# Attention units taken two heads at a time and spread between the gates of the branch merge

**Trace summary.** How to read it: one execution, slowest core, us unless ns; L and a number is a source line. 1 busy time by engine, 2 the same in 40 slices (tenths; PEclk the granted TensorE clock), 3 DMA queues, 4 the chain that set the end, 5 groups by cost and what they waited for, 6 DMA issues and landing times.

```text
span 2598.3 us, 28097 instructions
## 1 busy us (share of the span) xinstructions
PE 2339.5 (90%) x11760; PEld 1342.7 (52%) x11760; DVE 747.9 (29%) x1431; ACT 443.8 (17%) x729; POOL 425.6 (16%) x356
## 2 busy tenths in 40 slices
PE   5889998999999998699869899988999999959994
PEld 2746666655555554333347466756555555533332
DVE  1554434621111111211137444255111111131113
ACT  2221122420000002111031111234000000131112
POOL 0012202510000000255300222044000000015540
PEclk9899999999999998799979999999999999979996
DMA  7110001033233221858451000000322212157863
GB/s 301 70 47 19 31 19 39 1 122 122 92 143 118 93 81 49 312 209 298 163 227 65 33 17 33 31 11 25 138 89 105 113 74 97 48 229 260 314 215 133
DMA packets 56908, 297.94 MB, mean 115 GB/s; under 512 B 20048, under 2 KB 22352, under 8 KB 31184
## 3 DMA queue, kind: packets, MB, share of 16 engines
q1 hardware_dynamic: 22464, 158.34, 15.9%
q0 software_dynamic: 30528, 124.85, 13.1%
q10 hardware_dynamic: 3792, 12.96, 1.3%
HBM read 398.83 MB, written 30.41 MB: 165 GB/s over the span
## 4 chain that ended last, share of the span: by engine, by line
PE 85%; DVE 6%; ACT 3%; DMA 3%; POOL 1%; issue 1%; ACTq 0%; POOLq 0%; SPq 0%; DVEq 0%
PE ps L637 31%; PE ps L598 11%; PE ps L934 9%; PE ps L648 8%; PE ps L962 5%; PE ps L727 3%; PE ps L766 3%; PE ps L855 3%; PE ps L625 2%; PE ps L590 2%; PE ps L839 2%; PE ps L828 2%; ACT h_sb L1046 1%; PE ps L918 1%; DVE scr_sb L1321 1%
## 5 line engine op out<-in xcount | busy, mean ns | idle before, releaser
L637 PE MATMUL ps<-h_sb,ring_sb 128*128 128x512 f32 (+1 forms) x2880 | 810.4, 438 | 12.7 <-DVE scr_sb L1321 12.7
L637 PEld LDWEIGHTS ps<-h_sb,ring_sb 128*128 128x128 f32 x2880 | 443.7, 191 | 383.6 <-issue 347.7
L648 PE MATMUL ps<-ring_sb,h_sb 128*128 128x256 f32 (+1 forms) x960 | 203.6, 376 | 30.4 <-ACT h_sb L1046 25.4
L648 PEld LDWEIGHTS ps<-ring_sb,h_sb 128*128 128x128 f32 x960 | 176.7, 198 | 55.1 <-ACT h_sb L1046 25.8
L1321 DVE TENSOR_TENSOR scr_sb<-ps,scr_sb 128x640 f32<-128x640 f32 x48 | 39.6, 825 | 522.7 <-PE ps L598 522.7
L1721 POOL DMA_INDIRECT fm_sb<-w_gu,weight_row_sb x18 | 18.5, 1028 | 1014.2 <-issue 517.3
L1779 POOL TENSOR_SCALAR scr_sb<-scr_sb,rinv_sb 128x640 f32<-128x640 f32 (+3 forms) x80 | 114.8, 1436 | 274.2 <-DVE rinv_sb L1587 273.9
L598 PE MATMUL ps<-fm_sb,scr_sb 128*128 128x512 f32 (+1 forms) x512 | 148.9, 434 | 0.0
L1089 ACT ACTIVATE scr_sb<-ps 128x640 f32<-128x640 f32 x64 | 45.1, 704 | 602.4 <-PE ps L637 602.4
L598 PE MATMUL ps<-big_sb,ring_sb 128*128 128x512 f32 (+1 forms) x512 | 138.9, 434 | 3.1 <-DVE big_sb L1323 3.1
L934 PE MATMUL ps<-big_sb,h_sb 128*64 128x512 f32 x288 | 130.5, 607 | 6.4 <-DMA lpa_sb<-w_gu,weight_row_sb 6.4
(11 more groups left out here) (245 smaller groups left out, 2683.0 us busy)
## 6 DMA issues: line engine op xcount, KB each, us to landing
ring_sb<-ws SPq DMA_DIRECT2D x112, 1024.0 KB, 6.6
scr_sb<-wb SPq DMA_DIRECT2D x16, 512.0 KB, 4.9
fm_sb<-y_keep SPq DMA_DIRECT2D x8, 1024.0 KB, 7.9
lpa_sb<-lpa ACTq DMA_DIRECT2D x2, 2562.0 KB, 8.6
h_keep<-big_sb SPq DMA_DIRECT2D x10, 512.0 KB, 3.0
ring_sb<-w_gu SPq DMA_DIRECT2D x2, 2048.0 KB, 8.2
tmr_sb<-xT ACTq DMA_DIRECT2D x1, 2560.0 KB, 19.7
tmr_sb<-xT SPq DMA_DIRECT2D x1, 2560.0 KB, 11.9
```

Of the source, the lines that this page charges most:

```text
L637: mm = pe.matmul(dst[:, lo:hi_], w[:, k, :], h[:, k, lo:hi_], start=(k == 0), stop=(k == KT - 1))
L648: mm = pe.matmul(dst[:, (i - i0) * wide:(i - i0 + 1) * wide], h[:, k, i * P:(i + 1) * P], w[:, k, :], start=(k == 0), stop=(k == KT - 1))
```

**Timings so far.**

| what | us |
|---|---|
| median of 3 runs (lowest, highest) | 2596.02 (2593.02, 2598.72) |
| the profiled execution: its time, its span | 2600.08, 2598.3 |
| TensorE busy in the span | 2339.5 (90%) |
| VectorE, ScalarE, GpSimd busy | 747.9, 443.8, 425.6 |
| attention of layer 0, of layer 1 (first score to first gate) | 118.63, 116.42 |
| merge of layer 0, of layer 1 | 400.55, 392.79 |

**Computes.**

```python
parts, mods = pre_mix(x, c, lw)              # adaLN RMSNorm, then h @ w_in, split
a_out, _ = hgrn_mixer(hq, hi, hff, hfb, hog, lw['lb'], lw['hgrn_onorm_g'], s_hgrn)
b_out = na_latent(q, k, v, ck_na, cv_na, lw['na_rpb'])         # 4 heads: 512 latent + 128 context keys
c_out = chunk_mlp(mu, mv, lw['smlp_ws'], lw['smlp_b'])
d_out = swa_latent(rope_2d(sq), rope_2d(sk), sv, ck_swa, cv_swa, lw['swa_sink'])  # 4 heads, band of 3x128 keys
# na_latent / swa_latent: softmax(q k^T / 8 + bias) v ; context tokens read context keys only
def merge_branches(branches, gates, w_branch, w_out):
    br = jnp.stack(branches, axis=2)
    proj = jnp.einsum('blnc,ncd->blnd', br, w_branch)
    g = jax.nn.sigmoid(gates.reshape(*gates.shape[:2], N_BRANCH, D_MODEL))
    return jnp.sum(g * proj, axis=2) @ w_out
```

**Modification.** Attention now works on 20 units per layer, `ATT_PAIRS`: the same tile of two heads at once. The two heads sit on partitions 0 to 63 and 64 to 127 of the same tiles; their score products use different halves of the array's rows and different PSUM banks, and their value products write different halves of the partitions of one bank. The 32 gate and projection jobs of the merge are put in a new order, `MERGE_ORDER`: branches A and C of all blocks first (their inputs do not come from attention), then B and D. The first 17 of them, with the `ada` and `adat` jobs behind each, are put into the attention steps: one in each step whose unit is latent, none in the four steps of context units, and one in the step after the last unit. In a step TensorE issues the scores of unit u, the 512-column products of the gate, the turns of unit u-1, the rest of the jobs, and the values of unit u-1. A gate or projection now has its 512 latent columns and its 128 context columns in separate banks (`wide_of`, `narrow_of`) and separate loops; sigmoid and multiply are two instructions each. `wb` is cut into pieces of four jobs and loaded once branch A is done.

```diff
-ATT_UNITS = [(b, h, i) for b in ("na", "swa") for h in range(HEADS) for i in range(TILES)]
+ATT_PAIRS = [(b, a, i) for b in ("na", "swa") for a in range(2) for i in range(TILES)]
+MERGE_ORDER = [(d, nb) for nb in (0, 2) for d in range(KT)] + [(d, nb) for d in range(KT) for nb in (1, 3)]
...
+        latent = [k for k, (b, a, i) in enumerate(ATT_PAIRS) if i < LT] + [len(ATT_PAIRS)]
+        for m, (d, nb) in enumerate(MERGE_ORDER):
+            if m % 4 == 0:
+                self.branch_before.append(len(self.units) // 2)
+            if (d, nb) not in gates:
+                two = MERGE_ORDER[m:m + 2]
+                gates.update(zip(two, self.take(*[("in", COL["gates"] + n * D + e * P) for e, n in two])))
+            first = len(merge)
+            merge += [Job("gate", (d, nb), [gates[d, nb]]), Job("proj", (d, nb))]
+            if m % 4 == 3:
+                self.piece_last.append(len(merge))
+            merge += [Job("adat", w) for w in waiting]
+            waiting = []
+            while later and (m + 1) * n_later > KT * NB * given:
+                merge.append(self.ada(*later[0]))
+                waiting.append(later.pop(0))
+                given += 1
+            if m < len(latent):
+                self.dense += [range(first, first)] * (latent[m] - len(self.dense)) + [range(first, len(merge))]
...
-        sbs = view(scr, 0, 3, T + 1)
-        pts = view(scr, 1923, 2, T)
+        sbs = [view(tmr, 3200 + v * 2 * T, 2, T) for v in range(2)]
+        pts = [scr[:, 3328:3328 + 2 * T], tmr[:, 1280:1280 + 2 * T]]
         mvsq = view(scr, 3203, TILES, BW)
-        sg = view(scr, 0, 2, T)
-        mt = view(scr, 1280, 2, T)
-        wb = view(scr, 2560, 2, UNIT)
+        wb = view(scr, 0, 2, UNIT)
+        sg = view(scr, 2048, 2, T)
+        mt = tmr[:, 5760:5760 + T]
...
+        def wide_of(n):
+            return ps[:, 5 + n % 2, :]
+        def narrow_of(n):
+            return ps[:, 7, P * (n % 2):P * (n % 2) + P]
...
+                                sp.wait_ge(job_full, before.start["merge"] + before.piece_last[(n - 2) % KT])
                             if d < 2:
+                                sp.wait_ge(a_done.sem, a_done.at(L.l, 2))
+                            if d == 6:
                                 sp.wait_ge(att_o_full.sem, att_o_full.at(L.l, NAT))
...
+                elif j.kind == "gate":
+                    w = unit(j.units[0])
+                    for k in range(KT):
+                        pe.matmul(wide_of(n), w[:, k, :], h[:, k, 0:LAT], start=(k == 0), stop=(k == KT - 1))
+                        yield
+                    pe.wait_ge(narrow_out.sem, narrow_out.at(l, 2 * MERGE_ORDER.index(j.arg)))
+                    for k in range(KT):
+                        mm = pe.matmul(narrow_of(n), w[:, k, :], h[:, k, LAT:T], start=(k == 0), stop=(k == KT - 1))
...
+                    if d == 0 and nb_ == 0:
                         pe.wait_ge(a_done.sem, a_done.at(l, 2))
...
+                    if d == 0 and nb_ == 2:
+                        for a in range(2):
+                            pe.wait_ge(*out_at(L.job_at("mix_tm", "mlp", a)))
+                    if d == 0 and nb_ in (1, 3):
+                        pe.wait_ge(att_o_out.sem, att_o_out.at(l, NAT // 2 if nb_ == 1 else NAT))
+                    m = MERGE_ORDER.index(j.arg)
+                    q = m // 4
+                    if m % 4 == 0:
+                        pe.wait_ge(branch_in[q % 2].sem, branch_in[q % 2].at(l, 16 * (q // 2 + 1)))
+                    w = view(wb[:, q % 2, :], 2 * P * (m % 4), 2, P)
+                    for k in range(2):
+                        pe.matmul(wide_of(n), w[:, k, :], fm[:, BRANCH_AT[nb_] + k, 0:LAT], start=(k == 0), stop=(k == 1))
+                    pe.wait_ge(narrow_out.sem, narrow_out.at(l, 2 * m + 1))
+                    for k in range(2):
+                        mm = pe.matmul(narrow_of(n), w[:, k, :], fm[:, BRANCH_AT[nb_] + k, LAT:T], start=(k == 0), stop=(k == 1))
...
```

The attention on TensorE, and what ScalarE and VectorE do in a step (the lines that replace the old functions):

```diff
+                def scores(u):
+                    b, a, i = ATT_PAIRS[u]
...
+                    rows = [slice(HD * half, HD * half + HD) for half in range(2)]
+                    qs = [fm[r, q, i * P:(i + 1) * P] for r in rows]
+                    def latent(half):
+                        return pe.matmul(ps[:, half, 0:hi_ - lo], qs[half], fm[rows[half], k, lo:hi_], start=True, stop=True)
+                    def context(half):
+                        return pe.matmul(ps[:, 2 + half, 0:P], qs[half], ck[rows[half], :], start=True, stop=True)
+                    if u >= 1:
+                        pe.wait_ge(att_t_out.sem, att_t_out.at(l, u - 1))
+                    for half in range(2):
+                        mm = latent(half)
                     if u >= 2:
...
+                        pe.wait_ge(att_o_out.sem, att_o_out.at(l, u - 1))
                     if i < LT:
...
+                        for half in range(2):
+                            mm = context(half)
                     mm.then_inc(att_s_full.sem, 1)
...
+                def turn(u):
+                    b, a, i = ATT_PAIRS[u]
                     pe.wait_ge(att_p.sem, att_p.at(l, u + 1))
                     if u >= 1:
                         pe.wait_ge(att_t_out.sem, att_t_out.at(l, u))
...
+                    m = n_keys(b, i) // P
+                    pe.wait_ge(att_s_read.sem, att_s_read.at(l, min(u + 2, NAT)))
+                    for half in range(2):
+                        for k in range(m):
+                            j = half * m + k
+                            dst = banks(3, 2)[:, (j + 1) * P:(j + 2) * P] if j < 7 else ps[:, 0, (j - 7) * P:(j - 6) * P]
+                            mm = pe.transpose(dst, sbs[u % 2][:, half, k * P:(k + 1) * P], c("ident"))
                     mm.then_inc(att_t_full.sem, 1)
...
+                def values(u):
+                    b, a, i = ATT_PAIRS[u]
                     pe.wait_ge(att_t_out.sem, att_t_out.at(l, u + 1))
...
+                    pe.wait_ge(att_s_read.sem, att_s_read.at(l, min(u + 2, NAT)))
+                    if u >= 1:
+                        pe.wait_ge(att_o_out.sem, att_o_out.at(l, u))
...
+                    v, cv = (nav, pa("nv")) if b == "na" else (sv, pa("sv"))
+                    m = n_keys(b, i) // P
+                    for k in range(m):
+                        for half in range(2):
+                            c0 = HD * (2 * a + half if b == "na" else half)
+                            w = cv[:, c0:c0 + HD] if lo + k * P >= hi_ else v[:, lo // P + k, c0:c0 + HD]
+                            j = half * m + k
+                            mm = pe.matmul(ps[HD * half:HD * half + HD, 2, P:2 * P], w, pts[u % 2][:, j * P:(j + 1) * P],
+                                           start=(k == 0), stop=(k == m - 1))
                     mm.then_inc(att_o_full.sem, 1)
...
+                for step in range(NAT + 2):
+                    dense = job_range(L, L.dense[step] if step < len(L.dense) else ())
+                    if step < NAT:
+                        scores(step)
+                    for _ in range(8):
+                        next(dense, None)
+                    if 1 <= step <= NAT:
+                        turn(step - 1)
+                    for _ in dense:
+                        pass
+                    if 1 <= step <= NAT:
+                        values(step - 1)
...
+                    if m >= 2:
+                        act.wait_ge(*out_at(L.job_at("merge", "proj", MERGE_ORDER[m - 2])))
+                    act.activation(sg[:, m % 2, LAT:T], narrow_of(n), ACT.Sigmoid).then_inc(narrow_out.sem, 1)
+                    act.activation(sg[:, m % 2, 0:LAT], wide_of(n), ACT.Sigmoid).then_inc(job_out[n % 2], 1)
...
+                        for half in range(2):
+                            v = sbs[u % 2][:, half, 0:n]
+                            ins = act.activation(v, v, ACT.Exp, bias=nmx[:, u % 2, half:half + 1], accum_out=sums[:, u % 2, half:half + 1])
+                        ins.then_inc(att_exp.sem, 1)
+                    if step >= 1:
+                        u = step - 1
+                        b, a, i = ATT_PAIRS[u]
                         act.wait_ge(att_t_full.sem, att_t_full.at(l, u + 1))
                         if u >= 2:
                             act.wait_ge(att_o_full.sem, att_o_full.at(l, u - 1))
...
+                        m = 2 * n_keys(b, i) // P
+                        ins = act.activation(pts[u % 2][:, 0:min(m, 7) * P], banks(3, 2)[:, P:(min(m, 7) + 1) * P], ACT.Copy)
+                        if m > 7:
+                            ins = act.activation(pts[u % 2][:, 7 * P:m * P], ps[:, 0, 0:(m - 7) * P], ACT.Copy)
+                        ins.then_inc(att_t_out.sem, 1)
+                    for k in L.dense[step] if step < len(L.dense) else ():
+                        run_job(L, L.start["merge"] + k, L.parts["merge"][k])
...
+                    m = MERGE_ORDER.index(j.arg)
+                    g = sg[:, m % 2, :]
```

(21 more changed lines are left out.)

229 lines of the change are left out of this document (87 added, 142 removed).

**Outcome.** Faster: a run takes 4.0% less time than it did.

| what | before | after |
|---|---|---|
| median of the runs (lowest, highest), us | 2594.82 (4 runs) | 2491.94 (2488.95, 2495.25; 4 runs) |
| ratio, 95% interval | | 0.9602 [0.9582, 0.9621] |
| span of the profiled execution, us | 2598.3 | 2492.6 |
| attention and merge, layer 0 | 519.20 | 463.82 |
| attention and merge, layer 1 | 501.41 | 445.54 |

The account below looks back on a forecast made before the run. TensorE was taken as the bound almost everywhere. Terms 48 + 38 + 12 - 6 - 3 - 7 = 82 us, off a median of 2596.0, gave 2514 us (own range 2500 to 2535; overall range 2493 to 2553).

Parts of the forecast that it names:

- blocks of "na" and "swa": Attention blocks of two heads, paired: "na" 30.55 to 18.6 us, "swa" 24.06 to 14.6, four each, gaining 48 and 38 us.
- start and other excess: Attention's 16.6 us over the steady sum in both layers: a gate behind the first scores leaves 5, gaining 12 us.
- the `ada`'s wait: TensorE's wait for the projection's multiply before an ada: 0.15 us longer for each of 40, a loss of 6 us.
- giving out the values: VectorE's multiply and add delay giving out values, so context scores wait: 0.5 us in six "swa" steps, losing 3 us.
- clock behind context steps: Half clock after context-step waits: half of eight steps lose 1.7 us each, a loss of 7 us (0 to 14).
- "What gets longer", (a): The projection's multiply, split in two, grows from 0.82 to 0.97 us, lengthening each of 40 ada waits: 6 us lost.
- Scores and values of a pair at one head's price: In attention, two heads' half-array products run together; a latent "na" pair costs 3.77 us instead of 6.44.
- The context step: Attention step without a gate: TensorE waits 0.7 us before turns and 1.7 before values, 2.4 us together.
- The tight place at the sigmoid: Latent step, projection's short half: ScalarE's copies, table load and sigmoid, 4.5 to 4.7 us, just covered by TensorE's 4.76.
- Rival 3: Clock stays low through the latent step after each of eight context steps, costing 136 us: 2650 us, chance 0.04.
- Rival 4: Better outcome in attention: context waits at their low end and no clock loss, gain 101 us: 2495 us, chance 0.05.

Follow-up runs that it names:

- experiment 1: Changed kernel with no gate or projection in the attention steps, all put behind attention; 2712.1 us, ratio 1.0437 against the kernel before.
- experiment 4: Changed kernel with the values of a latent step right behind the projection, ahead of adat and ada; 2485.09 us, ratio 0.9573 against the kernel before.
- experiment 2: Changed kernel with the two heads' score and value products issued one head behind the other, not alternating; 2530.58 us, ratio 0.9747 against the kernel before.
- experiment 6: Changed kernel with step 0's gate and projection moved to the merge behind attention; 2501.33 us, ratio 0.9625 against the kernel before.
- experiment 7: Changed kernel with the gate's sigmoid replaced by a copy, so output is wrong; 2487.07 us, ratio 0.9564 against the kernel before.
- experiment 8: Changed kernel with ScalarE giving out turned blocks of context steps in 32-column pieces; 2519.2 us, ratio 0.9692 against the kernel before.

**Why the prediction came out too high.**

The mechanisms of pairing and cover were right, one term had the wrong sign, and the sum was too small by 24 us. Its terms, in us of gain:

| term | predicted | measured | from |
|---|---|---|---|
| blocks of "na" and "swa" | 86 | 90.6 | "na" block 17.72, "swa" 14.24 against 18.6, 14.6 |
| start and other excess | 12 | 16.6 | none of it is left in the profile after |
| the `ada`'s wait | -6 | +5 | before 38 waits, 21.8 us; after 26 waits, 16.7 us |
| giving out the values | -3 | -1 | what is left of the sum; the rows show 0.4 us (two waits of 0.2, L874) |
| clock behind context steps | -7 | 0 | clock 1.00 in both windows |
| elsewhere | 0 | -5.6 | not touched by the change |
| sum | 82 | 105.7 | spans 2598.3 and 2492.6; the terms are rounded |

**The step that failed** is "What gets longer", (a): "+0.15 us for each of 40: 6 us". It has both its size and its sign wrong. The size: I added the whole of the split multiply to the wait, 0.57 to 0.72. The rows of after have 0.64. The two multiplies of the latent step shown in the result, VectorE:

```profile
450.36 0.29 DVE L1408 TENSOR_TENSOR big_sb<-ps,scr_sb 128x128 f32<-128x128 f32 x1 [6.98 <-PE ps L718]
450.56 0.68 DVE L1410 TENSOR_TENSOR big_sb<-ps,scr_sb 128x512 f32<-128x512 f32 x1
```

The second starts 0.20 us after the first, which lasts 0.29, so the pair takes 0.88 us (450.36 to 451.24) and not 0.97, where the one multiply of before took 0.82. The sign: I counted only where the wait gets longer and not where it loses its place. In the merge of before a gate or an `ada` follows 38 of the 40 `adat` and waits for VectorE. In 12 latent steps of after an `adat` comes last of the dense work, and values and the next scores, which need nothing of that multiply, stand behind it. One of them:

```profile
615.23 0.51 PE L655 MATMUL ps<-cst_sb,o_sb 128*128 128x2 f32 x4
615.67 0.88 PE L917 MATMUL ps<-scr_sb,tmr_sb 128*64 128x128 f32 x12
```

Twelve times 0.65 us are 7.8 us that the forecast did not have. The trace of experiment 1, where no gate stands in attention, bears this out. Its waits behind an `adat` in layer 0, the largest two groups:

```profile
PE ps L650 <- DVE tmr_sb L1411: 7.7, 12, 0.6
...
PE ps L661 <- DVE tmr_sb L1411: 3.2, 5, 0.6
```

With the smaller groups it has 23 such waits in layer 0 and 15 in layer 1, 24.4 us, where the kernel after has 19 and 7, 16.7 us: the twelve are back, 7.7 us. The same question, what stands behind the wait, gave experiment 4 its 4 us of layer 0.

**The clock.** I took half of the eight context steps to lose 1.7 us, from one row where 3.41 us with 0.94 us of work were followed by half clock. In the profile of the kernel after it falls at none of the eight; in experiments 2, 4, 6 and 7, with the same waits, at 8 of 32. In experiment 8, where the second wait is 3.79 us in "na" and 2.7 in "swa", it falls each time and costs 2 us. So the size was about right, half of the steps was too many, and that it came to none is in part luck. The profile of before had a nearer case than the one I used, and rows 8 leave it out: low clock in the "swa" part of layer 0, behind a wait of 0.66 us.

```profile
518.36:525.19 6.83, 6.83 (x27) 5.07 (x26) 2.60 (x11) 2.09 (x6) 4.00 (x3) 0.50 0.00 1
```

**The start.** All 16.6 us went, and I had kept 5. Not all of it was the start: the 6.83 us at 0.5 just shown are in it too, up to 3.4 us of the 9.4 of layer 0. Experiment 6 shows that the first gate takes the start away: without it a wait of 3.25 us and 6.83 us at 0.5 come back in each layer, up to 6.7 of the 7.7 and 7.9 us. I had a reason for nearly all of it to go, a gate right behind the first scores, and still took off 4.6 us with no row for them.

**What held.** Scores and values of a pair at one head's price: predicted 3.77 us a latent pair, measured 3.62, and experiment 2 shows that without the alternation it is 1.15 more. The context step: predicted 2.4 us of waits, measured 2.0. The tight place at the sigmoid: predicted 0.1 to 0.2 us of cover, measured 0.2 behind the weight load, and experiment 7 shows nothing to win there. Rival 3, slower by a low clock: not here, but experiment 1 shows it where the gates are away. Rival 4 ("context waits at their low end and no clock loss", 2495, chance 0.05) is nearest in the number, but not what came: the context waits are 2.0 to 2.4 us and not 1.6, and its sum, 82 + 6 + 7 + 6, has a third term that its words don't name (the two named give 2501). All five terms of attention and merge erred to the same side. The four besides the blocks were each charged with what they could lose and not with what they could save, and the range treated them as if they would offset each other.

What is open: 5.6 us elsewhere. In the profile after, the clock is at 0.5 for 3.41 us at 887.54 and for 23.89 us at 993.36, where before had 20.48; the same stretches vary by up to 4 us between kernels that don't touch them (the stretch between the layers is 756.8 us in the kernel after, and 752.7 to 756.8 in experiments 2 to 6 and 8). I don't put it down to the change.

**What to carry to other kernels.**

Ask of each wait not only how long it will be but what will stand behind it: an instruction that needs nothing of the awaited result covers it, wherever it comes from. Two half-array products gain most if they alternate in the queue, and the time they save is worth something only if other work stands where the chain of softmax runs: pairs alone were 4% slower, pairs with gates 4% faster, and gates in every step 5%. When several uncertain terms of a sum are each set on the cautious side, move the range with them, not only its width.
